# Prompt attention rewritten: three slots of two banks, both heads' value products side by side, the 16 first tokens apart, the next pair projected between blocks

## The diff under test

Prompt attention is written anew. The order of work is a list of jobs that is laid out when the program is built, the same for all engines, without loops on the engines.

- A job takes a slot of two PSUM banks; three slots are used in turn. A unit is again one head's block of queries, but both heads of a block follow each other, and blocks run from the largest (8) to the smallest (0).
- The 16 first tokens are a block of their own (block 0), as queries and as keys. Block b > 0 holds 128 queries with 128 b keys in two banks, and the scores with the 16 first tokens stand beside them. For block 8, which fills both banks, they stand in a "spare" slot between its two units; there the maximum, the exponential and the sum are taken in two pieces.
- The value products of both heads of a block are issued alternately into the two halves of the partitions of one bank, and one copy takes them to `z`.
- The projection of a pair is cut into five jobs: REST (the columns behind 1024 and the first tokens' values), Q0, Q1, KEYS (both heads at once), VALUES. Those of pair 0 come first; those of the next pair follow blocks 8, 7, 6, 5 and 4. Queries, keys and values have two buffers.
- The causal mask and the identity are copied to a 32-bit type that TensorE takes in one pass.
- The first pair's weights are loaded in the queue of `rwkv`, the stage before; those of a later pair as soon as the products of the one before are through.

The diff, cut to its core; the removed lines are in the listing above.

```diff
+    def rwkv(self, z, last, w2a2, pair_w):
...
+                    sp.dma_start(pair_w[:, :].unsqueeze(1), io["w_pair"][0:1].rearrange("a p m -> p a m")).then_inc(self.counter("pair_w").sem, 16)
...
+    def prompt_attention(self, z, w, qsn, qpe, kps):
...
+        ORDER = (8, 7, 6, 5, 4, 3, 2, 1, 0)
+        NB, SLOTS = len(ORDER), 3
...
+        REST, Q0, Q1, KEYS, VALUES = range(5)
...
+        jobs, unit_at, block_end = [], {}, {}
+        for part in range(5):
+            jobs.append(("project", 0, part, None))
+        for p in range(PAIRS):
+            for n, b in enumerate(ORDER):
+                for e in range(2):
+                    unit_at[p, n, e] = len(jobs)
+                    jobs.append(("unit", p, n, e))
+                    if b == 8 and e == 0:
+                        jobs.append(("spare", p, n, e))
+                block_end[len(jobs)] = (p, n)
+                if p + 1 < PAIRS and n < 5:
+                    jobs.append(("project", p + 1, n, None))
...
+        def queries(b):
+            return slice(0, N_META) if b == 0 else slice(FIRST + P * (b - 1), FIRST + P * b)
...
+            bank = 2 * (s % SLOTS)
+            return ps[:, bank:bank + 2, :].rearrange("p a b -> p (a b)")
...
+            if b == 8:
+                return 2 * ((s - 1 if e else s + 1) % SLOTS) + e, 0
+            return 2 * (s % SLOTS) + b // 4, P * (b % 4)
...
+            QT, KT = sb("QT", [P, 2, 2, TP]), sb("KT", [96, 2, 2, TP])
...
+            V = sb("V", [P, 2, NB, P])
+            E, PT = sb("E", [P, SLOTS, 8 * P + N_META]), sb("PT", [P, 4, NB, P])
+            ident_r, causal_r = sb("ident", [P, P], F32R), sb("causal", [P, P], F32R)
+            mx, sums = sb("mx", [P, SLOTS, 2]), sb("sums", [P, SLOTS, 2])
+            nm, rs = sb("nm", [P, SLOTS]), sb("rs", [P, SLOTS])
...
+                    for p in range(1, PAIRS):
+                        sp.wait_ge(g["proj"].sem, g["proj"].at(5 * p))
+                        sp.dma_start(w[:, :].unsqueeze(1), io["w_pair"][p:p + 1].rearrange("a p m -> p a m")).then_inc(g["pair_w"].sem, 16)
...
+                    def slot_free(s):
+                        if is_part(s - SLOTS):
+                            pe.wait_ge(g["proj_out"].sem, g["proj_out"].at(part_number(s - SLOTS) + 1))
+                        elif s >= SLOTS:
+                            u = unit(s - SLOTS + is_spare(s - SLOTS))[3]
+                            pe.wait_ge(g["flip_a"].sem, g["flip_a"].at(flips_a(u)))
+                            pe.wait_ge(g["flip_v"].sem, g["flip_v"].at(flips_v(u)))
+                    def project(s):
+                        slot_free(s)
+                        if part == REST:
+                            pe.wait_ge(g["pair_w"].sem, g["pair_w"].at(16 * (p + 1)))
+                            c = TP - 8 * P
...
+                        elif part in (Q0, Q1):
+                            e = part - Q0
+                            for half in range(2):
+                                for k in range(3):
+                                    end = mm(ps[:, bank + half, :], wq[:, k, e * P:e * P + P], z[:, Z_Q + k, 512 * half:512 * half + 512], start=(k == 0), stop=(k == 2))
+                        elif part == KEYS:
+                            for half in range(2):
+                                for k in range(2):
+                                    end = mm(ps[:, bank + half, :], wk[:, k, :], z[:, Z_KV + k, 512 * half:512 * half + 512], start=(k == 0), stop=(k == 1))
+                        else:
+                            for b in range(1, NB):
+                                at = (b - 1) % 4 * P
+                                for k in range(2):
+                                    end = mm(ps[:, bank + (b - 1) // 4, at:at + P], z[:, Z_KV + k, queries(b)], wv[:, k, :], start=(k == 0), stop=(k == 1))
+                        end.then_inc(g["proj"].sem, 1)
...
+                    def scores(s):
+                        p, b, e, u, _, n = unit(s)
+                        slot_free(s)
+                        if b == 8 and e == 0:
+                            slot_free(s + 1)
...
+                        q, keys = QT[0:96, p % 2, e, queries(b)], KT[:, p % 2, e, :]
+                        before = P * (b - 1)
+                        for at in range(0, before, 512):
+                            c = min(512, before - at)
+                            mm(two_banks(s)[0:n, at:at + c], q, keys[:, FIRST + at:FIRST + at + c], start=True, stop=True)
+                        if b:
+                            to = two_banks(s)[0:n, before:before + P]
+                            mm(to, q, keys[:, queries(b)], start=True, stop=False)
+                            mm(to, ident_r[:, :], causal_r[:, :], start=False, stop=True)
+                        end = mm(meta_scores(s, b, e, n), q, keys[:, 0:N_META], start=True, stop=(b > 0))
+                        if b == 0:
+                            end = mm(meta_scores(s, b, e, n), ident_r[:, 0:n], causal_r[:, 0:n], start=False, stop=True)
+                        end.then_inc(g["scores"].sem, 1)
...
+                    def turn(s):
+                        pe.wait_ge(g["probs"].sem, g["probs"].at(u + 1))
+                        for j in range(b):
+                            nc.tensor.transpose(two_banks(s)[:, P * j:P * j + n], E[0:n, s % SLOTS, P * j:P * j + P], self.c("ident", slice(0, n), hi=n))
+                        nc.tensor.transpose(meta_turned(s, b, e, n), E[0:n, s % SLOTS, P * b:P * b + N_META], self.c("ident", slice(0, n), hi=n)).then_inc(g["flipped"].sem, 1)
...
+                    def values(p, order):
+                        pe.wait_ge(g["flip_a"].sem, g["flip_a"].at(flips_a(u)))
+                        pe.wait_ge(g["flip_v"].sem, g["flip_v"].at(flips_v(u)))
...
+                        bank = 6 + k % 2
+                        for j in range(b):
+                            for e in range(2):
+                                mm(ps[rr(e), bank, 0:n], V[:, p % 2, j + 1, rr(e)], PT[:, (u - 1 + e) % 4, j, 0:n], start=(j == 0), stop=False)
                         for e in range(2):
+                            end = mm(ps[rr(e), bank, 0:n], V[0:N_META, p % 2, 0, rr(e)], PT[0:N_META, (u - 1 + e) % 4, NB - 1, 0:n], start=(b == 0), stop=True)
+                        end.then_inc(g["values"].sem, 1)
...
+                    first_product(0)
+                    first_product(1)
+                    for s in range(len(jobs) + 1):
+                        if is_unit(s):
+                            turn(s)
+                        first_product(s + 2)
+                        if s in block_end:
+                            values(*block_end[s])
...
+                    def evacuate(s):
...
+                        elif part in (Q0, Q1):
+                            end = copy(QT[:, buf, part - Q0, 0:8 * P], two_banks(s))
+                        elif part == KEYS:
+                            for e in range(2):
+                                end = copy(KT[0:64, buf, e, 0:8 * P], two_banks(s)[rr(e), :])
+                        else:
+                            end = copy(V[:, buf, 1:NB, :], two_banks(s).rearrange("p (a b) -> p a b", b=P))
+                        end.then_inc(g["proj_out"].sem, 1)
...
+                    def flip(s):
+                        act.wait_ge(g["flipped"].sem, g["flipped"].at(u + 1))
...
+                        m = min(b, 4)
+                        if m:
+                            end = copy(PT[:, u % 4, 0:m, :], two_banks(s)[:, 0:m * P].rearrange("p (a b) -> p a b", a=m))
+                        if b < 4:
+                            end = copy(PT[0:N_META, u % 4, NB - 1, 0:n], meta_turned(s, b, e, n))
+                        end.then_inc(g["flip_a"].sem, 1)
...
+                    def out(p, order):
...
+                        copy(z[:, Z_K + p, queries(b)], ps[:, 6 + k % 2, 0:n]).then_inc(g["values_out"].sem, 1)
...
+                    def first_look(s):
+                        if is_unit(s):
+                            if unit(s)[3] % (2 * NB) == 0:
+                                queries_left(jobs[s][1])
+                            exp(s)
+                        elif is_part(s):
+                            evacuate(s)
...
+                    for s in range(len(jobs) + 1):
+                        if is_unit(s):
+                            flip(s)
+                        first_look(s + 2)
+                        if s in block_end:
+                            out(*block_end[s])
...
+                    def rotate(p, e):
...
+                        dve.wait_ge(g["proj_out"].sem, g["proj_out"].at(5 * p + Q0 + e + 1))
+                        tt(rot[64:96, :], QT[96:128, buf, e, :], rope[96:128, 1, :], ALU.mult)
+                        link(tt(QT[64:96, buf, e, :], QT[64:96, buf, e, :], rope[64:96, 0, :], ALU.mult))
+                        tt(QT[64:96, buf, e, :], QT[64:96, buf, e, :], rot[64:96, :], ALU.add).then_inc(g["q_rot"].sem, 1)
...
```

(38 more changed lines are left out.)

293 lines of the change are left out of this document (120 added, 173 removed).

## What the kernel has to compute

```python
s = jnp.einsum('bqhr,bkr->bhqk', ql, c_kv) + jnp.einsum('bqhp,bkp->bhqk', qp, k_pe)
s = jnp.where(key_pos[None, :] <= q_pos[:, None], s.astype(jnp.float32) * SM_SCALE, -jnp.inf)
p = jax.nn.softmax(s, axis=-1).astype(c_kv.dtype)
return jnp.einsum('bhqk,bkr->bqhr', p, c_kv)
...
o_a = jnp.einsum('bthr,rhv->bthv', o_lat, w_uv).reshape(b, t, H_A * V_DIM)
```

## Baseline

| | |
|---|---|
| median of 3 runs | 3233.76 us (3230.7 to 3240.08) |
| profiled execution | 3234.22 us, span 3232.5 us |
| TensorE busy | 2944.9 us, 91% of the span |
| VectorE, ScalarE, GpSimd busy | 1512.2, 988.2, 338.7 us |
| mean granted TensorE clock | 0.922 |
| DMA over the span | 216.76 MB, mean 67 GB/s |

### One profiled run, no edit

One profiled execution on the slowest core, in us unless ns is written; L12 is line 12 of the kernel. 1 busy time (PEld: TensorE's weight loads), 2 busy tenths in 40 slices (PEclk: granted clock), 3 DMA queues, 4 the chain that ended last, 5 costly groups with the idle time before them and its releaser, 6 DMA issues.

```text
span 3232.5 us, 69489 instructions
## 1 busy us (share of the span) xinstructions
PE 2944.9 (91%) x30269; PEld 2605.6 (81%) x30269; DVE 1512.2 (47%) x2565; ACT 988.2 (31%) x1817; POOL 338.7 (10%) x370
## 2 busy tenths in 40 slices
PE   8997788887888888989999999998989999999998
PEld 8996666764555555656899999987889989999997
DVE  3554444443433334421543444476765545345655
ACT  3102333321333333312422222333433322223333
POOL 1122222310000003410000000011111000000000
PEclk9997877766889888989999999999999999999999
DMA  3110000001000006740122222232332182222344
GB/s 122 40 40 29 5 4 4 4 5 57 1 8 10 0 0 191 227 175 7 66 64 67 66 66 67 77 105 92 111 96 68 59 61 71 66 66 92 119 136 139
DMA packets 92764, 216.76 MB, mean 67 GB/s; under 512 B 26881, under 2 KB 49826, under 8 KB 91714
## 3 DMA queue, kind: packets, MB, share of 16 engines
q1 hardware_dynamic: 86338, 193.71, 20.6%
q0 software_dynamic: 6144, 18.88, 1.9%
HBM read 205.11 MB, written 7.45 MB: 66 GB/s over the span
## 4 chain that ended last, share of the span: by engine, by line
PE 46%; DVE 4%; ACT 2%; issue 1%; DMA 1%; POOL 0%; ACTq 0%; DVEq 0%; POOLq 0%
PE ps L222 41%; PE ps L2150 4%; ACT ds_split L2195 1%; DVE ds_split L2342 1%; DMA ds_raw<-w_mlp_dram 1%; PE ps L2094 1%; DVE ds_y L2354 1%; DVE ds_x L2363 1%; ACT ds_rl L2307 1%; PE ps L2084 1%; DVE ds_rl L2505 1%; PE ps L2074 0%; DVE ds_h L2376 0%; DVE ds_wa L2415 0%; DVE ds_y L2511 0%
## 5 line engine op out<-in xcount | busy, mean ns | idle before, releaser
L222 PE MATMUL ps<-ds_u,ds_split 128*128 128x358 f32 (+1 forms) x4608 | 779.5, 329 | 30.9 <-DVE ds_y L2511 14.3
L222 PEld LDWEIGHTS ps<-ds_u,ds_split 128*128 128x128 f32 x4608 | 760.6, 190 | 42.7 <-issue 21.6
L222 PE MATMUL ps<-ds_h,ds_split 128*128 128x358 f32 (+1 forms) x4608 | 776.4, 328 | 10.9 <-DVE ds_y L2511 7.6
L222 PEld LDWEIGHTS ps<-ds_h,ds_split 128*128 128x128 f32 x4608 | 759.7, 189 | 20.1 <-DVE ds_split L2342 13.5
L2195 ACT CAST ds_split<-ds_raw 128x1024 fp32r<-128x1024 f32 x256 | 268.0, 1047 | 590.0 <-PE ps L222 566.4
L2342 DVE TENSOR_TENSOR ds_split<-ds_raw,ds_split 128x1024 fp32r<-128x1024 f32 x256 | 315.1, 1231 | 144.6 <-ACT ds_split L2195 144.6
L2511 DVE TENSOR_TENSOR ds_y<-ds_y,ps 128x358 f32<-128x358 f32 (+1 forms) x336 | 171.8, 524 | 235.8 <-PE ps L222 234.6
L222 PE MATMUL ps<-h,in_split 128*128 128x358 f32 (+1 forms) x1440 | 241.7, 329 | 12.0 <-DVE h L395 12.0
L2307 ACT ACTIVATE ds_rl<-ds_rl 128x358 f32<-128x358 f32 (+1 forms) x192 | 96.6, 503 | 500.4 <-DVE ds_rl L2505 500.4
L222 PEld LDWEIGHTS ps<-h,in_split 128*128 128x128 f32 x1440 | 237.4, 190 | 13.8 <-POOL in_split L383 10.9
L2505 DVE SCALAR_TENSOR_TENSOR ds_rl<-ps,ds_rstd 128x358 f32<-128x358 f32 (+1 forms) x192 | 101.5, 529 | 264.6 <-PE ps L222 257.5
(11 more groups left out here) (333 smaller groups left out, 3422.0 us busy)
## 6 DMA issues: line engine op xcount, KB each, us to landing
ds_raw<-w_mlp_dram SPq DMA_DIRECT2D x256, 512.0 KB, 3.5
sa_C<-pool_dram SPq DMA_DIRECT2D x128, 144.0 KB, 3.0
sa_C<-pool_dram POOLq DMA_DIRECT2D x128, 144.0 KB, 3.2
in_raw<-w_in_dram SPq DMA_DIRECT2D x20, 512.0 KB, 3.5
ds_x<-xc_dram SPq DMA_DIRECT2D x1, 4288.0 KB, 18.8
ds_wout<-w_out_dram SPq DMA_DIRECT2D x8, 512.0 KB, 6.6
z<-xc_dram SPq DMA_DIRECT2D x2, 1432.0 KB, 9.1
y_dram<-ds_x SPq DMA_DIRECT2D x2, 1432.0 KB, 10.8
```

Of the source, the lines that this page charges most:

```text
L222: last = self.nc.tensor.matmul(out, w[:, a, k, m], rhs[:, b, rk, at:at + c], start=(start and n == 0), stop=(stop and n == 2))
```

## On the chip

Run time went down by 2.3%.

The changed kernel takes 3161.9 us (median, 3157.7 to 3164.2) where the kernel before takes 3236.9 beside it: ratio 0.9768, 95% interval [0.9745, 0.9791]. The forecast was 3133 with a range of 3080 to 3190. The profiled execution took 3157.71 with a span of 3156.1.

The account below looks back on a forecast made before the run. VectorE's in-order queue was taken as the bound: 38.4 + 67.2 + 2 x 81.8 + 57.2 + 2.5 = 329 us at full clock, plus 23 for the clock, makes a 352 us stage and 3133 us in all; range 3080 to 3190.

Parts of the forecast that it names:

- VectorE's order: VectorE's queue in prompt attention: next reduce only after this unit's multiply, so softmax chains stand one behind the other.
- the sum at full clock: Prompt attention without clock loss: 329 us for 452.9; 81.8 a pair with projection, 57.2 for the last.
- the chains: VectorE's softmax sequences, reduce to multiply: 1.19 + 0.307 b us for b key blocks, 45.9 a pair in all.
- Value products: Both heads' value products on TensorE overlap in different partition halves: 62 ns a record as floor, 11.2 us a pair.
- Rival 2: The two heads' value products don't overlap: 5.2 us more a pair, some 17 in all, 3150 us; chance 0.10.
- The clock: Low clock over block 8 of pairs 1 to 3, after the small blocks: 7.8 us each, 23 in all; stage 352.
- Rival 3: The low clock lasts through Q0 and Q1: 14 us more a pair, 42 in all, 3175 us; chance 0.14.
- What the rotation costs: Rotations in VectorE's queue between blocks: 7.8 us a pair; Q0's waits 4 to 5 us for ScalarE's copy.
- Start and tail: Stage start to the end of the first block 8: 38.4 us; last values and copy: 2.5 us.
- What costs nothing: Weight loads, ScalarE's projection copies and block outputs add nothing beyond the counted waits; early first weights lose nothing.
- Rival 1: Softmax chains overlap and TensorE is the bound: pairs 61.8 us, stage 259, time 3040 us; chance 0.08.
- rival 4: Slower: the stage never leaves 1.2 GHz after its first pair begins; stage 497, time 3278 us; chance 0.04.

Follow-up runs that it names:

- experiment 8: Idle TensorE products that start at once, put in its waits, in two kernels: with later rotations 3096.5 us, on the changed kernel 3139.7 us.
- second kernel: The changed kernel with idle products that start at once at block 8 and behind Q0 and Q1: 3139.7 us, ratio 0.9721.
- experiment 4: Later rotations plus, in TensorE's and VectorE's queues only, scores of unit s+2 ahead of the turn of unit s: 3143.5 us, ratio 0.9726.
- Experiment 1: The changed kernel with each head's rotation issued one projection part later: 3121.8 us, ratio 0.9648.
- experiment 8's first kernel: The kernel with later rotations plus idle products straight behind block 8's first scores, 24 and 12 for its two heads: 3096.5 us, ratio 0.9595.
- experiments 8, 9: The latter: the later-rotations kernel with blocks ordered 8, 7, 6, 5, 0 to 4 (3136.8 us), or projection parts behind blocks 5 to 1 (3137.5 us).
- experiment 2: The changed kernel with scores of unit s+2 ahead of the turn of unit s, reordered on all three engines: 3227.6 us, ratio 0.9972.

## Afterwards

### Why the prediction was right or wrong

**What bounds the kernel, and VectorE's order: right.** The reduce follows the multiply, the rotation waits for ScalarE's copy (5.45, forecast 4 to 5), and the sum at full clock is confirmed to 1 us a pair by experiment 8. It is so term by term: in the second kernel's pair 1 the chains take 44.1 (forecast 45.9), the rotations 7.9 (7.8), the flips behind them 1.2 (1.7), the waits for TensorE 29.0 (26.4). That the errors cancel to 0.4 is luck; that each is small is not. That the order binds doesn't mean that another is better: experiment 4 lets the chains overlap and loses, by my reading to the three slots.

**Value products: the overlap right, its size and price wrong.** They overlap, but there is no floor of 62 ns. The 62 held the tail of the last record (28 in 1.75 give 62 here as well), and the earlier trace rows had the smaller figure: 5.07 us for 64 at 0.70 of the clock are 55 ns at full clock. A record costs 0.055 more. By the Trainium skill's "Up to 2×" it would be 0.054, half of 0.107 (TensorEngine Tiling (Array Packing), Theoretical Speedup; an estimate from that page); the trace agrees. Rival 2's price was 36, not 17.

**The clock: the term that was mis-sized, and its cause.** Forecast: 7.8 us at block 8 of pairs 1 to 3, 23 in all, because small blocks stand ahead. Measured against full-clock pairs (68.1, 82.2, 82.2 and 57.4): 10.1 + 13.2 + 7.1 + 4.7 = 35. Experiment 1, whose rotations hardly wait, splits it: against 60.8, 74.9, 74.9 and 57.4 in experiment 8's first kernel it pays 6.0 + 4.2 + 7.6 + 4.7 = 22.5. So block 8 of pairs 1 to 3 costs 16.5, less than the 23; pair 0 costs 6, and what stands behind the rotations 12.6, and for these two the forecast had nothing. Its reason, the small blocks, is neither shown nor ruled out: the clock fell inside the waits for the first turn of block 8 and for the scores behind a rotation, where no small block is near, but at several starts it fell before that wait, behind small blocks with gaps of under 1 us (experiments 8, 9). Why the same code falls at one start and not at another is open. Rival 3 (low through all of Q0 and Q1, 42 more) went too far: 12 more.

**What the rotation costs: a wait was counted, what it does to TensorE was not.** At full clock the later rotations save 7.3 a pair (82.2 to 74.9 in experiment 8), 22 in three; of the 35.5 by which experiment 1's stage is shorter the rest, 13, is the clock that they no longer let fall. The other 4 or 5 of the 40 between the medians lie outside these two traces.

**Start and tail.** 41.6 for 38.4, and 1.1 for 2.5. Of the 3.2 some 1.8 is the clock, which falls in the wait for the very first softmax: the turns behind it take 1.97 us and the scores 2.64, where the next turns and pair 1's scores take 1.09 and 1.74 at 1.00. The rest was not taken apart. The early weights save 9.4 at the start, 4.4 between the medians.

**What costs nothing.** The early load costs the stage before nothing that shows. That stage began 1.4 us later and took 7 us more, within its spread of 12 over kernels with the same code; why it varies is open, and a price of a few us could hide in it.

**The sum.** Stage: 3.2 for the start, 12 for the clock, 1.9 in the pairs' full-clock sums, less 1.4 in the tail: 15.7, of the 15.8 by which 367.8 exceeds 352. With 8.3 ahead of the stage that is 24 of the 25 us between 3133 and 3157.7. The measured time lies inside the range, but two of the forecast's signs did not come: pairs are 95.4 and 89.3 apart, 82 only at full clock, and the stages behind start at 1144 and not by 1120. Rival 1 (TensorE the bound) is ruled out by pairs of 82 at full clock, rival 4 by the time; but experiment 2 shows how near it is: an order that makes TensorE wait gave back 66 of 75 us, at a mean clock of 0.73.

### What to carry to other kernels

Add up the in-order queue of the engine that every chain passes, then ask of each wait of TensorE what runs right behind it. At half clock that work costs double (the same turns took 1.97 us for 1.09), so a wait can be paid for twice: filling a wait of 3.6 us a pair with products that need nothing gave back 5.7 us a pair in experiment 8. An instruction that waits for another engine goes as late in its queue as its user allows: one moved line (the rotation) gave 40 us, over half as much as the whole change. Before queues are reordered, count the buffers: here, with three slots, more overlap on VectorE raised its wait for scores from 44 to 132 us and lost 22.

### What the runs showed of the hardware that was not expected

- The granted clock fell within one idle wait: 1.00 at 900 to 901 with TensorE idle, 0.67 in the next microsecond, 0.50 in the one after. 24 products that started 2.58 us into such a wait ran at 0.50 (5.14 us); started at once (2.90 us), they kept 1.00 at the starts of pairs 1 to 3 of experiment 8's first kernel.
- A long wait did not always stand ahead. At the start of the changed kernel's pair 3, and of pairs 2 and 3 of experiment 8's second kernel, the clock fell to 0.50 with TensorE at work, behind waits of 0.37 and 0.67 us; the same waits at the start of that kernel's pair 1 left it at 1.00.
- TensorE busy without a gap (988 to 1001.8 in experiment 8's second kernel, at 1.00) did not save the clock behind the next wait of 0.76 us: 0.50 from 1004.
- Two 64-column products on different halves of the partitions cost 0.055 us a record in pairs, 0.108 one behind the other.
